# Warm-up products followed by 22 series of zeroed rounded products

### Which function is being tuned?

```python
for l in range(DEPTH):                       # DEPTH = 2, D_MODEL = 2048
    h = rms_norm(x, norm_mix[l])
    proj = h @ w_in[l]                       # 2048 x 5120
    q, k, v, hq, hf, hi, hg, cb, cc, ch = jnp.split(proj, split_idx, axis=-1)
    a = windowed_attention_with_sinks(q, k, v)        # 16 heads, 4 of keys and values
    o = hgrn2_mixer(hq, hf, hi, hg, S0, lb, g_norm)   # 4 heads of 128 x 128 states
    yc = short_conv(cc * ch, buf, conv_w[l])
    x = x + jnp.concatenate([a, o, cb * yc], axis=-1) @ w_out[l]
    h = rms_norm(x, norm_ffn[l])
    gate, up = jnp.split(h @ w_gate_up[l], 2, axis=-1)   # D_FF = 5632
    x = x + (jax.nn.silu(gate) * up) @ w_down[l]
y = rms_norm(x, norm_final)
```

### What was edited?

Two areas are laid into the wide buffer, which is unused at the start, each at a multiple of 512 bytes: `zero_w` of 384 and `zero_m` of 4096 elements per partition. GpSimd sets both to zero; the three waits on its constants now ask for 7 instead of 5. After the 23 warm-up products come 22 series. Each series is one fp32 product of the warm-up's form, then fp32r products of a 128x128 part of `zero_w` with 288 columns of `zero_m`, accumulated into one PSUM bank: ten of them in 21 series, each with one pair of byte offsets, and 24 in the last one, where the offsets change within the series. No result of them is read.

```diff
+        warm = [wide[0] + (-wide[0]) % 512, wide[1]]
+        zero_w = sub(warm, "zero_w", [P, 384], F32R)
+        warm[0] = warm[0] + (-warm[0]) % 512
+        zero_m = sub(warm, "zero_m", [P, 4096], F32R)
         temp = area(23 * 1024)
...
-            a.wait_ge(ones_set, 5)
+            a.wait_ge(ones_set, 7)
             a.activation(one_col[:, 1:2], eps[:], ACT.Copy)
...
-                v.wait_ge(ones_set, 5)
+                v.wait_ge(ones_set, 7)
                 half_masks(l)
...
             e.memset(qz[:], 0.0).then_inc(ones_set, 1)
+            e.memset(zero_w[:].bitcast(F32), 0.0).then_inc(ones_set, 1)
+            e.memset(zero_m[:].bitcast(F32), 0.0).then_inc(ones_set, 1)
...
-            t.wait_ge(ones_set, 5)
+            t.wait_ge(ones_set, 7)
             for _ in range(AWAKE):
                 t.matmul(mb[0][:, 0:P], mean_x[:], mean_x[:], start=True, stop=True)
+            def series(pairs):
+
+                t.matmul(mb[1][:, 0:P], mean_x[:], mean_x[:], start=True, stop=True)
+                for i, (w_at, m_at) in enumerate(pairs):
+                    t.matmul(mb[0][:, 0:TOK], zero_w[:, w_at // 4:w_at // 4 + P], zero_m[:, m_at // 4:m_at // 4 + TOK],
+                             start=(i == 0), stop=(i == len(pairs) - 1))
+
+            for m_at in (8, 16, 24, 40, 48, 56, 72, 80, 96, 112, 144, 160, 176, 192, 208, 224, 240, 248):
+                series([(0, m_at)] * 10)
+            for w_at, m_at in ((16, 16), (32, 32), (0, 512)):
+                series([(w_at, m_at)] * 10)
+            series([(640 * (k % 2), 1152 * k) for _ in range(2) for k in range(4) for j in range(3)])
```

### Where does the old version spend its time?

The page is one execution under the profiler, slowest core; times in us unless marked ns, Lnnn a source line. Parts: engine busy times, 40 slices in busy tenths (PEclk is TensorE's granted clock), DMA queues, the critical chain, the costliest instruction groups (busy, mean ns, idle before and its releaser), DMA issues.

```text
span 2544.0 us, 51052 instructions
## 1 busy us (share of the span) xinstructions
PE 2530.7 (99%) x19426; PEld 2503.1 (98%) x19426; DVE 1475.7 (58%) x2011; ACT 1016.2 (40%) x1412; POOL 330.8 (13%) x279
## 2 busy tenths in 40 slices
PE   9999999999999999999999999999999999999998
PEld 9999999999999999999999999999999999999998
DVE  6678787555554445555545787775555444555544
ACT  5454554333333333333334545443333333333333
POOL 3011003111110011111100200131111000111111
PEclk9999999999999999999999999999999999999999
DMA  6545445454455444454455554454444554544553
GB/s 233 173 159 182 158 143 170 157 165 165 165 171 168 157 165 165 165 165 166 165 166 166 177 174 153 142 166 166 165 165 165 165 168 163 165 165 165 166 166 136
DMA packets 116516, 420.84 MB, mean 165 GB/s; under 512 B 13840, under 2 KB 15120, under 8 KB 116368
## 3 DMA queue, kind: packets, MB, share of 16 engines
q1 hardware_dynamic: 109296, 397.72, 47.2%
q0 software_dynamic: 4112, 14.78, 1.8%
q10 hardware_dynamic: 3024, 7.16, 0.9%
HBM read 411.06 MB, written 11.87 MB: 166 GB/s over the span
## 4 chain that ended last, share of the span: by engine, by line
PE 97%; DVE 1%; ACT 1%; issue 0%; DVEq 0%; POOL 0%; POOLq 0%
PE gp L1601 31%; PE gp L1605 31%; PE gp L1603 31%; PE mb L1654 1%; PE mb L1765 0%; PE mb L1778 0%; PE mb L1847 0%; PE mb L1786 0%; PE mb L1663 0%; ACT sc L564 0%; PE mb L1712 0%; PE mb L1729 0%; ACT sc L562 0%; DVE wlo L767 0%; PE mb L1840 0%
## 5 line engine op out<-in xcount | busy, mean ns | idle before, releaser
L767 DVE TENSOR_TENSOR wlo<-raw,whi 128x1024 fp32r<-128x1024 f32 x754 | 987.0, 1343 | 362.7 <-ACT whi L427 359.3
L427 ACT ACTIVATE whi<-raw 128x1024 fp32r<-128x1024 f32 x754 | 768.7, 1051 | 583.6 <-PE gp L1605 549.5
L1601 PE MATMUL gp<-xh,whi 128*128 128x288 f32 x4096 | 885.7, 297 | 0.0
L1605 PE MATMUL gp<-xl,whi 128*128 128x288 f32 x4096 | 877.0, 295 | 0.0
L1603 PE MATMUL gp<-xh,wlo 128*128 128x288 f32 x4096 | 875.0, 295 | 0.0
L1601 PEld LDWEIGHTS gp<-xh,whi 128*128 128x128 f32 x4096 | 656.5, 188 | 7.7 <-issue 5.9
L1603 PEld LDWEIGHTS gp<-xh,wlo 128*128 128x128 f32 x4096 | 659.2, 188 | 0.0
L1605 PEld LDWEIGHTS gp<-xl,whi 128*128 128x128 f32 x4096 | 655.7, 188 | 0.0
L1605 PE MATMUL gp<-fl,whi 128*128 128x288 f32 x1408 | 303.2, 296 | 0.0
L1603 PE MATMUL gp<-fh,wlo 128*128 128x288 f32 x1408 | 301.1, 295 | 0.0
L1601 PE MATMUL gp<-fh,whi 128*128 128x288 f32 x1408 | 301.0, 294 | 0.0
(11 more groups left out here) (266 smaller groups left out, 1656.2 us busy)
## 6 DMA issues: line engine op xcount, KB each, us to landing
raw<-wstream SPq DMA_DIRECT2D x754, 512.0 KB, 4.3
s<-s_cache POOLq DMA_DIRECT2D x8, 512.0 KB, 10.6
hs_out<-s ACTq DMA_DIRECT2D x8, 512.0 KB, 3.3
caches_out<-caches POOLq DMA_DIRECT2D x8, 496.0 KB, 8.7
x<-x_in ACTq DMA_DIRECT2D x4, 576.0 KB, 8.6
kct<-kt_cache POOLq DMA_DIRECT2D x4, 512.0 KB, 6.1
vct<-v_cache POOLq DMA_DIRECT2D x4, 512.0 KB, 6.8
y_out<-x SPq DMA_DIRECT2D x3, 576.0 KB, 2.9
```

What stands on the lines that cost most here:

```text
L427: a.activation(whi[slot][:], raw[slot][:], ACT.Copy).then_inc(hi_ready, 1)
L767: v.tensor_tensor(wlo[slot][:], raw[slot][:], whi[slot][:].bitcast(F32), ALU.subtract).then_inc(lo_ready, 1)
L1601: t.matmul(outs[c], whi[slot][:, k, c * P:(c + 1) * P], mv_hi, start=first, stop=False)
L1605: mm = t.matmul(outs[c], whi[slot][:, k, c * P:(c + 1) * P], mv_lo, start=False, stop=end)
```

### How fast was the old version?

| | before |
|---|---|
| time, median of 2 | 2547.3 us (2547.22 to 2547.39) |
| the profiled execution: its time | 2545.56 us |
| the profiled execution: its span | 2544.0 us |
| TensorE products busy | 2530.7 us (99%), 19426 records |
| TensorE weight loads busy | 2503.1 us (98%) |
| VectorE busy | 1475.7 us (58%) |
| ScalarE busy | 1016.2 us (40%) |
| GpSimd busy | 330.8 us (13%) |
| TensorE's share of the chain of waits | 97% |

### Faster or slower?

New time over old: 1.0148, so slower.

| | before | after |
|---|---|---|
| time, median of 2 | 2547.3 us | 2584.89 us |
| the profiled execution's span | 2544.0 us | 2583.3 us |
| TensorE products busy | 2530.7 us, 19426 records | 2566.2 us, 19704 records |
| VectorE / ScalarE / GpSimd busy | 1475.7 / 1016.2 / 330.8 us | 1474.3 / 1016.4 / 332.3 us |

The ratio is 1.0148, with a 95% interval of 1.0104 to 1.0191: slower by 37.6 us in the medians and by 39.3 us in the spans of the two profiled executions. The 278 new records are the 234 rounded products and two for each of the 22 fp32 ones.

What follows compares the result with a forecast made beforehand. TensorE, busy for 99% of the span, was taken to bound the kernel from first warm-up product to final norm; 3.9, 4.7 and 31.2 us sum to 39.8 us, forecast 2587.5 us, 1.6% more, range 2581 to 2600 us.

Steps and rivals of the forecast that it cites:

- the 234 rounded products: After the warm-up: 21 x 10 + 24 products of 128x288 at 0.133 us each, 31.2 us together.
- the two memsets: Ahead of the warm-up: 384 and 4096 elements, some 0.85 ns per further element, take about 3.9 us.
- the 22 fp32 products: After the warm-up, in its form: two records a product at an estimated 0.107 us a record, 4.7 us.
- from 6 to 11 records: In the warm-up: counts per microsecond rise so, straddling records included, so it ends at the upper of its two rates.
- collisions between the two operands' reads: In the rounded products: if half took 0.25 us, 13.7 us more, about 2601 us; the strongest way to the other side.
- a pitch of 0.12 us: In the rounded products: 288 columns at 2.4 GHz would instead give 2584 us.
- almost nothing is given back: At the start: ScalarE and VectorE split the first slabs meanwhile, saving almost nothing, as TensorE hardly waited for them.

Runs made afterwards that it cites:

- run 2: Not a run's label: the words "a run 2 us longer" mean a run of the kernel before that takes 2 us more.

### Why was the prediction right?

The prediction said 2587.5 us in a range of 2581 to 2600 us, slower but by less than 2%; the kernel took 2584.89 us against 2547.3 us.

The main cause is that 39.79 us of new work and waiting stand on TensorE ahead of its first real product, and nothing behind it absorbs delay: that product started at 49.58 us instead of 9.79, and the span rose by 39.3 us. In the traces of the kernel before, the changed one and five variants of it, in which a part of the change or the warm-up is left out, moved or resized, the first real product moved by up to 44 us, and the time from it to the end by at most 0.5 us. (All columns but the median time are from one profiled execution of each; the series are the 22 groups of one fp32 product and ten or 24 rounded ones.)

| kernel | median time | warm-up starts | first real product | span | from that product to the end |
|---|---|---|---|---|---|
| before | 2547.3 | 1.74 | 9.79 | 2544.0 | 2534.2 us |
| changed | 2584.89 | 5.55 | 49.58 | 2583.3 | 2533.7 us |
| memsets alone, no series | 2547.98 | 5.56 | 12.90 | 2546.7 | 2533.8 us |
| memsets beside the warm-up | 2579.95 | 1.75 | 44.32 | 2578.1 | 2533.8 us |
| all rounded products at byte offset 0 | 2583.77 | 5.56 | 49.05 | 2582.8 | 2533.8 us |
| six series each of 144, 288 and 512 columns | 2589.38 | 5.56 | 54.02 | 2587.8 | 2533.8 us |
| no warm-up | 2578.96 | none | 43.94 | 2577.7 | 2533.8 us |

Term by term:

- It put the two memsets at 3.9 us, from the lengths of two smaller ones (its rate of 0.85 ns an element gives nearer 4.0). They took 0.42 and 3.52 us, overlapping a little, and the warm-up started 3.81 us later. With the memsets moved beside the warm-up, which then waited only for the old constants, it started at 1.75 us again and the time fell to 2579.95 us, of which about 3.8 us are the memsets' and the rest a shorter warm-up.
- It put the 22 fp32 products at 4.7 us, by an estimate of 0.107 us a record. They took 0.22 us each, 4.8 us; a record came every 0.112 us at the warm-up's upper rate. Its "from 6 to 11 records" a microsecond is a slip, as the row it was read from has 7 products (and 6 weight loads), but nothing rests on the 6.
- It put the 234 rounded products at 31.2 us, by the pitch (the distance from one start to the next) of 0.133 us of the real ones. They took 31.1 us. That ten zeroed products accumulate into one bank cost nothing more.
- It named collisions between the two operands' reads, at odd distances in SBUF, as the way to a slower time: 2601 us if half of the products took 0.25 us. In the changed kernel every ten products took 1.30 to 1.34 us, whatever their offsets, and with all rounded products at offset zero the series took 35.73 us instead of 35.92. So that risk was 0.2 us and not 13.7.
- It gave 2584 us for a pitch of 0.12 us, the 2.4 GHz rate. No series went at it: 0.133 us was the price at 288 columns, and with products of 512 columns it was 0.232 us, where 2.4 GHz would be 0.213. That 2584 us is near the measured time is an accident of the base and the stalls, below.
- It said that almost nothing is given back. That was 0.42 us, from three stalls in the first 23 us, one of them a wait for the split activations, which in the changed kernel were ready long before the series ended.

The sum was 39.8 us and its counterpart in the trace 39.79 us. The mechanism was right, but so close a match is luck: the three terms were off by about 0.1 us each, in both directions. The forecast stood 0.4 us above 2547.3 + 39.8 = 2587.1, with no reason given, and the measured time another 2.2 us lower. 0.4 us of that are the stalls. The rest, 1.8 us, comes from a step that the prediction took without saying so: that the median of two runs, 2547.3 us, was the kernel's time. The profiled execution, from which its terms were read, took 2545.56 us, and 2545.56 + 39.8 - 0.4 is 2585.0 us, next to the measured 2584.89. In 13 later runs the kernel before took 2545.33 to 2547.49 us, with a median of 2545.67; against that median the change costs 39.2 us.

It also took the warm-up as equally long in every run. In six traces the same 46 warm-up records needed 6.65 to 8.11 us to the next product: 13 to 28 of them came 0.213 us apart, the others 0.112 us. It is tempting to explain the 2 us between runs of the kernel before by this spread, but its one trace speaks against that. It has a warm-up of 8.05 us, near the longest of the six, and yet its time is among the shortest of that kernel; a run 2 us longer would need a warm-up of some 10 us, which no trace shows. What makes these 2 us stays open.

On the warm-up the Trainium skill, "TensorE: Matmul & The Clock Gate", Part 1, says that the count of slow products at the beginning differs between runs of the same kernel. The traces agree as far as they go, with those 13 to 28 slow records for one sequence of products, in kernels that differ elsewhere.

### What carries over to other kernels?

Where one engine is busy for 99% of the span and its order is fixed, ask only when its first real instruction starts: the delay of that one start gave the change of the span to 0.5 us in every kernel here. Price inserted work by the distance of starts of the same form in the trace (0.133 us), not by the duration of its record (295 ns) nor by columns over the clock (0.120 us). And before a few microseconds are attributed, look at more than two runs of the base: here nearly 2 us of the forecast's miss were the base, which lay 1.6 us lower in 13 runs than in two, and no effect of the change.

### What did the runs show of the hardware?

- The distance of starts of fp32r products with 128 rows and 128x128 weights follows two regimes at the upper rate. In the kernel whose series were 144, 288 and 512 columns wide, 144 columns went at 0.112 us, and 288 and 512 at 0.132 and 0.232 us, which is 0.45 ns a column. The Trainium skill, "TensorE: Matmul & The Clock Gate", "LDWEIGHTS (loading the stationary operand)", gives the load of weights as columns over 1.2 GHz; an estimate by that page of the Trainium skill is 0.107 us for 128. The 0.112 us measured are 5% more, and the fp32 products of the warm-up, with 128 columns of weights, came 0.213 us apart at the lower rate, so the trace agrees only roughly, and only at the upper rate. That the load is what holds the narrow products is the likeliest reading and was not tested with fewer weights. The same page of the Trainium skill, "Back-to-back issue gap", gives a lone product's gap when warm as columns over 2.4 GHz plus 2.5 ns, an estimate of 0.216 us for 512; the 0.232 us measured here are more.
- The lower rate at the start isn't seen in the granted clock that the windows print. In the kernel without a warm-up, the windows of TensorE before, across and after the rise, as busy time and count, clock, share of DMA, GB/s:

```profile
5.55:8.55 3.00, 3.00 (x12) 1.00 1.04 414
8.55:11.12 2.57, 2.57 (x13) 1.00 1.01 417
11.12:14.25 3.13, 3.13 (x26) 1.00 1.02 418
```

The clock reads 1.00 in all three, while the first holds 12 records in 3.00 us and the last 26 in 3.13 us. The trace's record of the granted clock has its first entry, full clock, only at 10.79 us, where the distance of starts falls; before it there is no entry, and the windows print 1.00. In the seven traces that entry comes 3.0 to 6.1 us after TensorE's first product. For the rate before it, the distance of starts has to be read.

- A stretch made mostly of products of zeros doesn't keep TensorE at the low rate: in that kernel the 0.240 us of a 288-column product became about 0.133 us within the second series, 5.2 us after TensorE's first product. Two fp32 products of a nonzero constant lay among the zeroed ones, so zeros alone weren't tested.
